# A diffusion-transformer layer on eight cores: latent group first, later tile transposes, spread modulation blocks, accumulating stores

**Trace summary.** How to read it: one execution, slowest core, us unless ns; L and a number is a source line. 1 busy time by engine, 2 the same in 40 slices (tenths; PEclk the granted TensorE clock), 3 DMA queues, 4 the chain that set the end, 5 groups by cost and what they waited for, 6 DMA issues and landing times.

```text
span 3538.4 us, 39600 instructions; the slowest of 8 cores (3519.2 to 3538.4 us)
## 1 busy us (share of the span) xinstructions
PE 2982.6 (84%) x14954; PEld 1387.5 (39%) x14954; DVE 1343.8 (38%) x1753; ACT 1008.9 (29%) x1687; POOL 278.8 (8%) x308
## 2 busy tenths in 40 slices
PE   1488886889899999999825545999989999999995
PEld 1233443434344444444313222345434444444442
DVE  1215332444034343345333332445544043343445
ACT  2115643332221020123213222666422221120222
POOL 0000000100100100100011122000000000001000
PEclk7699998999999999999967777999999999999998
DMA  9996679774983755748851014116574644746645
GB/s 197 181 158 118 104 129 190 172 108 66 132 107 50 95 69 73 96 71 188 206 77 24 1 24 41 24 25 113 152 115 57 95 60 69 93 63 89 82 78 178
DMA packets 367281, 351.03 MB, mean 99 GB/s; under 512 B 59238, under 2 KB 342630, under 8 KB 356342
## 3 DMA queue, kind: packets, MB, share of 16 engines
q0 software_dynamic: 331136, 246.58, 50.0%
q1 hardware_dynamic: 35958, 101.92, 8.9%
HBM read 550.96 MB, written 44.07 MB: 168 GB/s over the span
## 4 chain that ended last, share of the span: by engine, by line
PE 72%; DMA 14%; DVE 5%; ACT 3%; issue 3%; POOL 2%; DVEq 0%; SPq 0%; ACTq 0%; POOLq 0%
PE PS L1213 70%; DMA M<-w_mod 6%; DMA M<-yp 2%; PE PS L1214 2%; POOL M L1219 2%; ACT M L1215 2%; DVE M L1219 2%; DMA M<-rpbpad 1%; DVE M L1221 1%; DMA sak<-M 1%; DMA M<-w_down 1%; ACT M L1216 1%; DMA M<-ys 1%; DMA sav<-M 1%; DVE stats L1222 1%
## 5 line engine op out<-in xcount | busy, mean ns | idle before, releaser
L1213 PE MATMUL PS<-M 128*128 128x512 bf16 (+1 forms) x12928 | 2844.1, 378 | 130.9 <-DVE M L1219 44.3
L1213 PEld LDWEIGHTS PS<-M 128*128 128x128 bf16 x12928 | 1257.4, 100 | 1626.3 <-issue 279.8
L1221 DVE SCALAR_TENSOR_TENSOR M<-PS,taps,M 128x1020 f32<-128x1020 f32 (+1 forms) x352 | 451.0, 1281 | 735.6 <-ACT M L1215 716.5
L1215 ACT ACTIVATE M<-PS,taps 128x1024 f32<-128x1024 f32 x176 | 211.7, 1204 | 945.1 <-PE PS L1213 945.1
L1219 DVE TENSOR_TENSOR M<-PS,M 128x512 f32<-128x512 f32 (+2 forms) x328 | 210.9, 662 | 590.2 <-PE PS L1213 361.2
L1216 ACT COPY M<-PS 128x512 f32<-128x512 f32 (+5 forms) x295 | 200.8, 691 | 689.3 <-PE PS L1214 409.5
L1214 PE MATMUL PS<-identb,M 128*128 128x128 bf16 x1300 | 121.5, 240 | 273.7 <-DVE M L1218 101.4
L1215 ACT ACTIVATE M<-M 128x1024 f32<-128x1024 f32 (+4 forms) x240 | 229.8, 957 | 427.9 <-DVE M L1221 301.8
L1219 DVE TENSOR_TENSOR M<-M 128x1024 bf16<-128x1024 f32 (+4 forms) x154 | 164.2, 1066 | 164.1 <-POOL M L1219 74.5
L1214 PEld LDWEIGHTS PS<-identb,M 128*128 128x128 bf16 x1300 | 95.3, 107 | 327.9 <-issue 308.1
L267 POOL DMA_DIRECT2D M<-w_up x96 | 112.5, 1177 | 1043.5 <-PE PS L1213 1035.9
(11 more groups left out here) (51 smaller groups left out, 582.4 us busy)
## 6 DMA issues: line engine op xcount, KB each, us to landing
M<-w_up POOLq DMA_DIRECT2D x80, 1024.0 KB, 14.1
M<-w_mod POOLq DMA_DIRECT2D x24, 2048.0 KB, 19.3
M<-w_down POOLq DMA_DIRECT2D x32, 1408.0 KB, 10.7
M<-w_in POOLq DMA_DIRECT2D x18, 2048.0 KB, 25.2
M<-xp SPq DMA_DIRECT2D x16, 1024.0 KB, 11.2
M<-w_out POOLq DMA_DIRECT2D x8, 2048.0 KB, 19.0
yp<-M SPq DMA_DIRECT2D x16, 1024.0 KB, 5.4
M<-xs SPq DMA_DIRECT2D x16, 1024.0 KB, 7.1
```

Source lines behind the costliest of these rows:

```text
L1213: "matmul": lambda e, kw: e.matmul(**kw),
L1215: "activation": lambda e, kw: e.activation(**kw),
L1221: "scalar_tensor_tensor": lambda e, kw: e.scalar_tensor_tensor(**kw),
```

**Old kernel.**

| what | value |
|---|---|
| time, median of 3 runs | 3,537.77 us |
| time of the profiled execution | 3,539.92 us |
| its span, slowest core (core 3) | 3,538.4 us |
| TensorE busy with matmuls | 2,982.6 us (84%) |
| VectorE, ScalarE, GpSimd busy | 1,343.8, 1,008.9, 278.8 us |
| granted TensorE clock, mean of core 3 | 0.926 |
| data moved by the DMA engines | 351.03 MB |

**Task.**

```python
def modulation(cond, w_mod, b_mod):
    m = jax.nn.silu(cond) @ w_mod + b_mod
    return jnp.split(m, 6, axis=-1)          # shift1, scale1, gate1, shift2, scale2, gate2

# for each group (context xp with c_ctx; latent xs with c):
    h = rms_norm(x, g_attn_pre) * (1 + sc1) + sh1
    qa, ka, va, qb, kb, vb = project(h, w_in)     # 8 heads A, 8 query and 2 key/value heads B, 128 wide
    # context: oa = attend(qa, ka, va); ob = attend(rms(qb), rms(kb), vb); ka, va, kb, vb are outputs too
    # latent : oa = neighbourhood_attention(qa, ka, va, cache_a_k, cache_a_v, rpb)   8 x 16 window, bias, + 256 cached keys
    #          ob = attend(rope_2d(rms(qb)), [cache_b_k | rope_2d(rms(kb))], [cache_b_v | vb])
    o = concat(oa, ob) @ w_out
    x = x + ga1 * rms_norm(o, g_attn_post)
    h = rms_norm(x, g_ffn_pre) * (1 + sc2) + sh2
    f = conv_ffn(h, w_up, conv_w, conv_b, w_down)  # gated, width-3 convolution over the positions
    x = x + ga2 * rms_norm(f, g_ffn_post)
```

**Modification.** The latent group is now computed first and the context group second (GROUPS). The loads of the first caches and the first bias table are issued ahead of the first projection, and masking a table is a step apart from loading it. The bias rows are laid out on the host by _bias_rows, so that two transfers fill a table instead of eight. A tile's transposes run in the middle of a projection tile, at least two tiles after their own, in the projection bank that is idle (or in banks 0 and 1), and in the latent group ScalarE copies them out. The modulation blocks of the first residual gate and of the channel sub-layer are spread over the projections, the output projection and the four parts of the channel sub-layer. The last residual is added by the transfer itself (accum_op), without the read-back, and its sums of squares are taken as the down-projection's banks are emptied, in both groups. The shift of attention B in the latent group also takes account of the largest norm among the cached keys.

```diff
+    def dma_add(out, in_, sem, rk=(), wk=()):
...
+        return S.add("pool", lambda e, o=out, i=in_: e.dma_start(out=o, in_=i, accum_op=ALU.add), [out], [in_], rk, wk, dma_sem=sem)
...
-        MODS = [(2, 0), (2, 1), (2, 2), (2, 3), (3, 0), (3, 1), (3, 2), (3, 3)]
-        for g in range(2):
-            for n, nm in enumerate(ORDER):
+
+        MODS = {"qA0": [], "kA0": [(2, 0)], "vA0": [(2, 1), (2, 2), (2, 3)], "kvB": [(3, 0)], "qB0": [(3, 1)], "qB1": [(3, 2)], "kA1": [(3, 3)],
+                "vA1": [(4, 0)], "qA1": [(4, 1)]}
+        MOD_AT = {(2, 0): 32, (2, 1): 48, (2, 2): 112}
+        early = [("in", "qA0"), ("in", "kA0"), ("m", (2, 0)), ("in", "vA0"), ("m", (2, 1)), ("m", (2, 2)), ("m", (2, 3))]
+        for g in GROUPS:
+            out_at = [0, 0, 0, WX_AT]
+            if g == GROUPS[0]:
+                for kind, what in early:
+                    if kind == "in":
+                        add_in(g, what)
+                    else:
+                        add_mod(*what, MOD_AT.get(what), ("S",) if what == (2, 0) else ())
+            for nm in ORDER[3 if g == GROUPS[0] else 0:]:
                 add_in(g, nm)
-                if g == 0 and n < 8:
-                    add_mod(*MODS[n])
-            for j in range(4):
-                wadd("out%d_%d" % (g, j), [(w_out3[:, :, j * 512:(j + 1) * 512], 0, 512)], (16, 512), slot() if j < 3 else WX_AT,
-                     () if j < 3 else ("X%d" % g,))
-            if g == 0:
-                for cq in range(4):
-                    add_mod(4, cq, E_AT)
+                if g == GROUPS[0]:
+                    for m in MODS[nm]:
+                        add_mod(*m)
...
+            add_out(2)
+            if g == GROUPS[0]:
+                add_mod(4, 3, E_AT)
...
-                    if g == 0 and qd == 0:
-                        add_mod(5, j)
+                         H_AT if at4 else slot(), ("HL",) if at4 else ())
+                    if g == GROUPS[0] and j == 0:
+                        add_mod(5, qd)
...
-        def final(g, G, x_at, junk, pre=None):
-
-            f_of = f_tiles()
+        def final(g, G, f_of, ss_of):
+
             for t in range(NT):
-                yield from final_tile(g, t, G, mf(x_at + 8 * (t % 2), 2048), junk, f_of[t])
-
-        def final_tile(g, t, G, x2, junk, f, ss4=None):
-            dma("sp", x2, yg[g][t * 128:(t + 1) * 128, :], "x%d" % (t % 2), rk=[("y", g, t)])
+                yield from final_tile(g, t, G, f_of[t], ss_of[t], 1)
+
+        def final_tile(g, t, G, f, ss4, parts):
             ss = newstat()
-            if ss4 is None:
-                op("act", "activation", out=junk, in_=f, func=AF.Square, accum_out=ss)
-            else:
-                op("dve", "tensor_reduce", out=ss, in_=ss4, axis=AX.X, op=ALU.add)
+            op("dve", "tensor_reduce", out=ss, in_=ss4, axis=AX.X, op=ALU.add)
             rs = rstd(ss, 1, 1.0 / D)
             yield 1.0
-            op("dve", "scalar_tensor_tensor", out=f, in0=f, scalar=rs, in1=G, op0=ALU.mult, op1=ALU.mult)
-            op("dve", "tensor_tensor", out=f, in0=f, in1=x2, op=ALU.add)
-            dma("sp", yg[g][t * 128:(t + 1) * 128, :], f, "yo%d" % (t % 2), wk=[("y", g, t)])
+            w = D // parts
+            for k in range(parts):
+                cs = slice(k * w, (k + 1) * w)
+                op("dve", "scalar_tensor_tensor", out=f[:, cs], in0=f[:, cs], scalar=rs, in1=G[:, cs], op0=ALU.mult, op1=ALU.mult)
+                dma_add(yg[g][t * 128:(t + 1) * 128, cs], f[:, cs], "yo%d" % ((t * parts + k) % 4), rk=[("y", g, t)], wk=[("y", g, t, k)])
...
+        LAG = 2
+        pend = []
+
+        def flush(banks):
+            while pend:
+                pend.pop(0)(banks[len(pend) % len(banks)])
+
+        def dense_in(g, nm, dbanks, tbanks=None, mods=()):
+
 
             W = w_get("in%d%s" % (g, nm))
-            pend = []
+            mods = list(mods)
+            nmods = len(mods)
 
             def nbank():
                 dcnt[0] += 1
                 return dbanks[dcnt[0] % len(dbanks)]
+
+            def mid():
+                if len(pend) >= LAG:
+                    if tbanks is not None:
+                        pend.pop(0)(tbanks[icnt[0] % len(tbanks)])
+                    else:
+                        pend.pop(0)(dbanks[(dcnt[0] + 1) % len(dbanks)])
+
+            def mod_at(n):
+                while mods and n >= 8 * (nmods - len(mods) + 1) // nmods:
+                    v, cq = mods.pop(0)
+                    mod_block(v, cq, nbank(), pend)
...
                         if c == 7:
+                            mid()
                             yield 1.75
-                    evict_tok(g, nm, t, b, ic, qv, kv, vv, pend, tbanks)
-                    while len(pend) > 1:
-                        pend.pop(0)()
+                    evict_tok(g, nm, t, b, ic, qv, kv, vv)
                     yield 1.75
-                while pend:
-                    pend.pop(0)()
+                    mod_at(t + 1)
...
-        def trs(g, src, nh, dst, ic, pend, tbanks):
-            tb = tbanks[ic % len(tbanks)]
-
-            def go():
+                    trs(g, tmpb, 2, kv[:, :, 256 + t * 128:256 + (t + 1) * 128], ic)
+
+        def trs(g, src, nh, dst, ic):
+            def go(tb):
                 for i in range(nh):
                     tr(bankb(tb)[:, i * 128:(i + 1) * 128], src[:, i * 128:(i + 1) * 128])
                 s3 = bankb(tb)[:, 0:nh * 128].rearrange("p (h t) -> p h t", h=nh)
-                if g == 0 and ic % 2:
+                if g == 1 or ic % 2:
...
+        def cache_B(at, nat, b):
             qv, kv, vv = views_B()
             for ch in range(2):
...
+                kn = newstat(4)
                 for ch in range(2):
                     st = mb(at + ch * 0.5, 256)
                     for h in range(2):
                         tr(bankb(b)[:, h * 256 + ch * 128:h * 256 + (ch + 1) * 128], st[:, h * 128:(h + 1) * 128])
+                        op("act", "activation", out=mb(nat, 128), in_=st[:, h * 128:(h + 1) * 128], func=AF.Square,
+                           accum_out=kn[:, 2 * ch + h:2 * ch + h + 1])
                 op("act", "copy", out=kv[:, :, 0:256], in_=bankb(b)[:, 0:512].rearrange("p (h t) -> p h t", h=2))
+
...
-        def bias_tables(half):
+        def bias_load(half):
             op("dve", "memset", ap=TB[:, :, :, :], constant=0.0)
-            for h in range(4):
-                for i in range(2):
-                    dma("pool", TB[i * 64:(i + 1) * 64, h, i:i + 15, :],
-                        bass.AP(rpbpad, 64 - 48 + (4 * half + h) * 15 * 31, [[1, 64], [31, 15], [1, 64]]), "tb%d" % (2 * h + i))
+            for i in range(2):
+                dma("pool", mb(S_AT, 4096).rearrange("p (h a) -> p h a", h=4)[i * 64:(i + 1) * 64, :, i * 64:i * 64 + 960],
+                    rpbt[:, 4 * half:4 * half + 4, :], "tb%d" % i)
+
+        def bias_mask():
...
+        g = GROUPS[0]
         mod_begin(1, 160, 0)
         mod_begin(0, 164, 1)
-        n1 = Side(norm1(0, 172, 112, [(4, 5), (6, 7)]), 9.0)
+        n1 = Side(norm1(g, 144, (112, 116), [(4, 5), (6, 7)]), 9.0)
         for v in (1, 0):
             for cq in range(4):
                 n1.step()
                 mod_block(v, cq, 2 + cq % 2)
         n1.finish()
...
-
-        for g in range(2):
+        dma("sp", ropeR, ropeR_d, "c8")
+        cgoA = cache_A(0, 194, 0)
+        cgoB = cache_B(198, 196, 1)
+        bias_load(0)
+        mark("S")
+
+        for g in GROUPS:
             x_d, y_d = xg[g], yg[g]
-
-            if g == 0:
-                mod_begin(2, 138, 0)
-                mod_begin(3, 196, 1)
-                mods = iter(MODS)
-                nxt = lambda: next(mods)
-                for nm in ("qA0", "kA0", "vA0"):
-                    run_all(dense_in(0, nm, (4, 5, 6, 7), (0, 1), nxt()))
-                mod = {nm: m for nm, m in zip(ORDER, MODS)}
-                sA = Side(attn_A0(range(4), 0, lambda h: True), 12.0)
-                for k, nm in enumerate(("kvB", "qB0", "qB1")):
-                    corun(dense_in(0, nm, (6, 7), (1,), mod[nm]), 28.5, sA, 1.0 / (3 - k))
-                sA.finish()
-                sB = Side(attn_B(0, (0, 1), ((4, 5),), lambda h: True), 28.0)
-                for k, nm in enumerate(("kA1", "vA1")):
-                    corun(dense_in(0, nm, (6, 7), (2,), mod[nm]), 28.5, sB, 1.0 / (2 - k))
-                sB.finish()
+            first = g == GROUPS[0]
+            mods = MODS if first else {nm: () for nm in ORDER}
+
+            if first:
+                mod_begin(2, 186, 0)
             else:
-                G2 = load_gate(1, 0, 176, "gt")
-                sF = Side(final(0, G2, 184, mb(172, 2048)), 16.0)
-                for k, nm in enumerate(("qA0", "kA0", "vA0")):
-                    corun(dense_in(1, nm, (4, 5, 6, 7), (0, 1)), 28.5, sF, 1.0 / (3 - k))
+                G2 = load_gate(1, GROUPS[0], 172, "gt")
+                sF = Side(final(GROUPS[0], G2, f_tiles(), fss), 16.0)
```

(125 more changed lines are left out.)

95 lines of the change are left out of this document (53 added, 42 removed).

**Effect.** New time over old: 0.9431, so faster.

| | before | after |
|---|---|---|
| time, median (us) | 3,537.92 | 3,343.63 |
| ratio, with 95% interval | | 0.9431 (0.9346 to 0.9516) |
| span of the profiled execution, slowest core (us) | 3,538.4 | 3,352.7 |

The account below looks back on a forecast made before the run. The prediction took TensorE to bound the kernel wherever it is fed, with the change acting where it starves. Gains of 252 us less 7 us charged gave 3,293 us, range 3,190 to 3,400.

Parts of the forecast that it names:

- six terms: Gains of 50, 35, 87, 40, 20 and 20 us across attention gaps, weight waits, kernel end and state stores, 252 us together.
- the largest term: Three slices in the latent group's first windowed attention, some 43 us idle each: 29 of each return, 87 us in all.
- The middle of that stage: Between the two bias-row gaps, late transposes in a bank attention does not use return 87 us of TensorE idling.
- Partly through a higher clock: Part of the 87 us in the latent first windowed attention was to come from a granted clock above 0.73.
- The gap before that stage: Before the first half of attention, early loads of caches and first bias table return 50 of 65 us idle.
- Around the second half of the bias rows: Masking the second bias table after a projection returns 35 of 44 us that TensorE idles there.
- Spread modulation blocks: Of 108.9 us of TensorE waits for modulation weights, the opening blocks stay; spreading the others gives 40 us.
- The end: At the kernel's end, the final residual without its read-back returns 20 of 36 us idle.
- State stores away from the modulation loads: Moving the state stores away from the modulation loads returns 20 us; no stage was named.
- Charges: 7 us lost: accumulating transfers ahead of weight loads in GpSimd's queue, late transposes holding a projection bank until ScalarE copies.
- the strongest rival: ScalarE's copies hold 24 tiles in the projection bank, accumulating transfers delay weights; time ends at 3,560 us; no separate chance.

**Why the prediction held, and where its terms were off.**

The prediction said 3,293 us, from six terms that return 252 us, less 7 charged. The time is 3,343.63 us, 194 us under 3,537.92. Times of stages below are of core 5 in one profiled execution of each kernel, and there 209.8 us went: the six terms returned 230.5 us, and 20.7 were lost, 17.1 of them in a stage that the prediction put at nothing. The mechanism of the largest term was right and measured; that the sum of the smaller ones came close is in part luck, as three of them were too large and one came about by other causes.

**Main cause.** The largest single part of the gain comes from the transposes of the projection tiles beside the latent group's first windowed attention. In the kernel before, VectorE's copy that freed their bank stood in VectorE's list behind the next tile's rotary addition, which waits for GpSimd; TensorE's attention transposes needed the bank and waited 89.8 us for that copy, up to 8.8 us at a time. With the later transposes, ScalarE's copy and a third staging buffer in the kernel before, and nothing else, the stage fell from 341.2 to 252.7 us and the kernel to 0.9756 of its time (0.9706 to 0.9806), 86 us. With the transposes and the copy alone undone in the changed kernel, the stage rose from 255.4 to 318.2 us and the kernel took 0.9547 of the time before instead of 0.9431. The two runs differ by 26 us in the stage; the staging buffer, which the second keeps, may be part of that, and no run took it alone.

**The middle of that stage, 87 us forecast: size right, reason half right.** The stage lost 85.8 us. The prediction credited transposes "two tiles late in a bank that attention does not use", which is enough by itself but not needed. With them one tile late and in the shared bank, but copied by ScalarE, the stage took 255.3 us, the full gain; with the bank alone shared 250.7; with VectorE copying from the idle bank two tiles late 259.1. So the change has two cures for one fault, and each is enough. The prediction also put a wait of 35.9 us for cached keys into this stage; in the trace it lies in the gap before it.

**"Partly through a higher clock": not so.** On core 5 the granted clock in the stage rose from 0.74 to 0.84. On core 1 of the changed kernel it stayed at 0.73 and the stage took 258.9 us against 255.4. TensorE was busy for 184.7 us there against 166.7, so the slower clock went into time that it would have waited, and was worth 3.5 us at most.

**The gap before that stage, 50 us forecast: 33 us, and what held it was in the main not what was named.** The prediction credited early loads of caches and bias table. The waits for cached keys (59.6 us on core 5 before) are gone, but the chain tells another cause. In the kernel before, core 5, it reads:

```profile
1704.05 13.09 DMA M<-yp
...
1730.95 14.27 DMA M<-yp
...
```

Read-backs of the context's first residual, each followed by VectorE's addition, were 47.7% of the chain from 1,664 to 1,816 us, the gathers of bias rows 14.2%, cached keys 2.5%. The clearing of the bias table stood in VectorE's list behind those additions, and the gathers behind the clearing. The prediction counted the read-backs only at the kernel's end. In the changed kernel no last residual lies beside the latent projections; those of the context, which now have one beside them, took 6.3 us longer than before (111.3 against 105.0), with no read-back. The latent projections now lie at the start of the kernel, where the DMA engines are full (share 1.01), and wait 15.3 us for a block of projection weights. No run took order, bias rows, caches and residual apart.

**Around the second half of the bias rows, 35 us forecast: 25 us** in attention B (199.1 to 174.1), by the stated reason. Before, TensorE stood there once for VectorE's masking of the table, behind the gathers; that wait is gone:

```profile
PE PS L1213 <- DVE M L1219: 24.9, 1, 24.9
```

The stage now carries two modulation blocks; with one of them moved away it took 169.0 us.

**Spread modulation blocks, 40 us forecast: 42.5 us in the output projections and channel sub-layers, and not all net.** The prediction took its term from 108.9 us of waits for modulation weights; 91.4 us of these lay in the opening, which stays, so that row could give 17.5 us at most. Those waits went, and others for weights beside them: in the output projection and the channel sub-layer of the group that comes first, TensorE waited before, on core 5, 19.8 us for modulation weights and 10.9, 8.4 and 4.2 us for output, up- and down-projection weights, 43.3 us in all, and after for none; some of it was replaced by waits for other engines. Bunching two of the vectors again cost 29 us in the latent output projection and channel sub-layer, with 26.9 us of waits for weights back in them, and gave 17 us back elsewhere; the time of the kernel was 0.9453 against 0.9431, with overlapping intervals. What of the 42.5 us comes from spreading and what from the order of the weight blocks stays open.

**The end, 20 us forecast: 16.1 us, by the stated reason.** The last down-projection of the last group took 101.5 us instead of 117.6. Before, read-backs were 26.7% of its chain; after, there are none.

**What the prediction put at nothing: 17.1 us in the last down-projection of the group that comes first** (87.9 to 105.0). Spreading the last gate's blocks made the last of them end there: SyncE stores its rows, and the next group's input tiles stand behind that store in SyncE's list. With the gate's blocks back in the first part of the channel sub-layer this stage took 93.4 us, so 11.6 us are theirs; of the other 5.5 no run shows the cause. This takes back all that the end gained.

**State stores away from the modulation loads, 20 us forecast: a gain of 27.7 us in the context's three stages, but not by this reason.** Its first projections became longer, 105.0 to 111.3 us, and the stores still hold their chain. The chain of the changed kernel there, core 5:

```profile
1930.48 14.07 DMA sak<-M
...
1945.29 23.50 DMA sak<-M
...
1969.54 17.99 DMA sav<-M
...
```

The gain lies in the attention stages after them (133.1 to 117.5 and 97.5 to 79.1 us). Part of it is work that left: five modulation blocks that were computed in these two stages are now computed in the latent group, and TensorE's busy time fell from 112.4 to 104.9 and from 81.8 to 77.2 us. So the term's size is luck. In attention B TensorE's wait of 12.7 us for VectorE went away; the diff gives that stage a second pair of accumulation banks, which would do it, but no run took that alone.

**Charges, 7 us forecast: not seen where they were placed.** ScalarE's copies from a projection bank cost nothing against any other arrangement (250.7 to 259.1 us), so the strongest rival, with 24 tiles held up by ScalarE, did not happen. The accumulating transfers held up no weights in the context's first projections, where TensorE waits for none; in the last stage it waits 4.5 us for weights, against 2.5 before. On the slowest core, with the last of these transfers taking up to 15.9 us to land, GpSimd waited 3.6 us for them at the kernel's end.

**The slowest core.** Some of the 51 us above the predicted value is one or two cores with a lower clock in an execution. Windows of the changed kernel, core 1, for the first windowed attention, attention B and the output projection of the latent group:

```profile
271.10:530.00 258.90, 184.65 (x1057) 94.38 (x1056) 109.00 (x260) 110.37 (x224) 69.34 (x107) 0.73 0.33 51
530.00:715.90 185.90, 178.61 (x773) 71.84 (x772) 70.23 (x40) 116.52 (x177) 6.32 (x7) 0.92 0.38 56
804.50:959.10 154.60, 145.21 (x647) 63.68 (x645) 54.60 (x75) 44.92 (x105) 9.92 (x9) 0.80 0.65 142
```

Core 5 took 174.1 us for the second at a clock of 1.00 and 136.7 for the third at 0.95. These two stages put 29.7 us between the cores, whose spans differ by 34.2 us, and the metric takes the slowest.

**What to carry to other kernels.**

Where one engine's list holds both a step that waits for a slow neighbour and a copy that frees a buffer for the bottleneck, the copy inherits the wait: move the copy to another engine, or give the bottleneck another buffer at a later place; here one of them was enough, and a run of each alone told it. The same holds for a transfer queue: a small store that waits for late data holds back every load behind it, so moving work later also moves its store in front of new loads. The stage that waited in a ring of engines gained next to nothing from a faster clock (3.5 us from 0.73 to 0.84); look for the in-order wait first. And a wait on a profile says where an engine stood, not what began it: the wait for cached keys began with read-backs on another engine's list.

**What was not expected of the hardware.**

In one execution the same instructions took 154.6 us on core 1 at a granted clock of 0.80 and 136.7 us on core 5 at 0.95, though TensorE idled less on core 1 (9.4 us against 14.9). What lowered the clock there the trace doesn't show. On core 3 it took 136.9 us at 0.95. In the first windowed attention the clock hardly mattered: at 0.73, 0.78 and 0.84, in executions of the changed kernel and of the one with the old place and ScalarE's copy (0.78), the stage took 258.9, 255.3 and 255.4 us.
